# A side computation in two column halves, one matmul group earlier, and another order of token differences in a feed-forward stage

## The chip, the cores and the metric

The kernel runs on one core of a Trainium2 chip. The metric is the device time in microseconds of one execution. Its five instruction streams are TensorE (PE; its weight loads are listed as PEld), VectorE (DVE), ScalarE (ACT), GpSimd (POOL) and the queue that issues the loads (SP). They run side by side and meet only at semaphores.

## The reference

The reference is a two-layer diffusion block on 256 context and 512 latent tokens of width 1024. Layer 0 is neighbourhood attention and a dense SwiGLU, layer 1 a gated delta net and a mixture of experts. Each layer is modulated by a vector `silu(c) @ ada_w[layer] + ada_b[layer]`, for two condition vectors (`c` and `c_ctx`). The stage that the diff touches computes

```
def _swiglu(h, w_in, w_out):
    a, b = jnp.split(h @ w_in, 2, axis=-1)
    return (jax.nn.silu(a) * b) @ w_out
```

with a hidden width of 2816 (22 chunks of 128), for 768 tokens. Beside it the kernel computes most of layer 1's modulation, 44 of its 48 column groups of 128, which no instruction of the stage needs.

## The kernel before

The stage is `swiglu`. Tokens lie along the columns in two halves of 384, features on the 128 partitions. Both of its matrix products use a scheme with seven block products in place of eight. Each block product needs sums and differences of blocks, of tokens (T1 to T4, OT1 to OT4) and of weights.

**The loop (up projection).** 11 iterations with two bodies each make 22 bodies, one for a chunk of the hidden width. In a body:

- SP loads the chunk's weights (two DMAs of 512 KB) once the P4 product of two bodies before is done, and the slab of `ada_w` for this body (256 columns, 1 MB) once the sums of the body before are done.
- GpSimd makes four weight sums `s1` to `s4` of 128x512 for the next chunk (lines 1097 to 1102).
- TensorE runs the products in the order P1, P5, P6, P2, P7, P3, P4, each of four matmuls (line 1147; the trace shows two records for each). Between P3 and P4 stand four small matmuls with a matrix of ones (line 1173), which sum `acc` over its partitions, and after P4 one that turns the result (line 1181).
- VectorE first makes `acc`, the products of the slab with the two condition vectors summed over eight row blocks: two multiplications (line 1266) and 14 multiply-adds (line 1268), each 128x256. A pair waits for the pair before. Only then come its additions over P2, P7 and P3 (lines 1273, 1276, 1279), the product with P4 (line 1283), the modulation (line 1287) and the second product (line 1292).
- ScalarE copies P1, P5 and P6 out, applies silu and copies the four rows of sums.

VectorE and TensorE take their work in order, so VectorE begins the sums of a body after the previous body's line 1292. P4 needs the addition over P7 (`summed`).

**The output stage (down projection).** Four pairs of output column groups, each with seven products P1, P2, P5, P6, P3, P7, P4 of 11 matmuls (line 1190). For each pair GpSimd makes four weight sums of 128x1408 (lines 1121, 1123, 1126, 1130); here they are called sum 1 to sum 4. P5 needs sum 1, P6 sum 3, P3 sum 4. VectorE makes the token differences OT1 to OT4 once, each 128x4224 (lines 1312, 1314, 1318 for OT3, 1321 for OT4), and adds every product into the residual (`add`, line 1306). P6 needs OT2, P7 OT3, the last P4 OT4.

After the stage `reorder` and the next norm follow behind a barrier.

Of the kernel before, what the change touches and what calls it, by code (L numbers as in the profile page):

```python
# [202 lines left out]
def const(m, at, cols=P):  # L203
    return m.const[:, at:at + cols]
# [770 lines left out]
def swiglu(m):  # L975
# [18 lines left out]
    ada_in, = semaphores(m, "ffn", "ada_in")
# [6 lines left out]
    up = m.ring[:, 2 * SLOT:4 * SLOT]  # L1001
    T1, T2, T4 = (up[:, n * HK * HT:(n + 1) * HK * HT].rearrange("p (k t) -> p k t", k=HK) for n in range(3))
    T3 = m.H[:, 0:HK, HT:TOK]
    ada_slab = up[:, 3 * HK * HT:3 * HK * HT + ADA * KD * P].rearrange("p (k n) -> p k n", k=KD)
    acc = up[:, 3 * HK * HT + ADA * KD * P:3 * HK * HT + 3 * ADA * KD * P // 2].rearrange("p (v n) -> p v n", v=2)[:, :, 0:ADA * P]
    adaw = dram["ada_w"][1].rearrange("(k p) n -> p k n", p=P)
    wo = dram["ffn_w_out"][0].rearrange("(k p) n -> p k n", p=P)
    B = m.psum
# [22 lines left out]
    OT3 = G[:, 0:HF, HT:TOK]  # L1031
    buffers += [m.ht[:, O_T:O_T + QUARTER], cut(m, FK * TOK, QUARTER)]
    buffers = [b.rearrange("p (k n) -> p k n", k=HF) for b in buffers]
    buffer_in = list(out_in) + [w_in[0], w_in[1], ada_in]
    HELD = ((0, 1, 2, 3, 4), (5, 6, 4, 0, 1), (2, 3, 1, 5, 6), (4, 0, 6, 2, 3))
    UP_DONE = CREDIT + FK * len(UP)
    loads = {}
# [10 lines left out]
    with nc.Block() as block:  # L1048

        @block.sync  # L1050
        def _(sp):
            def body(i, c, first):
                if not first:
                    sp.wait_ge(product, done(i - 1, c, "P4"))
                    load_swiglu_chunk(m, sp, c, bass.ds(i * (CHUNKS * P) + c * P, P))
                sp.wait_ge(acc_ok, i * (CHUNKS * 2 * KD) + (c + 1) * 2 * KD)
                sp.dma_start(ada_slab, adaw[:, :, bass.ds(i * (CHUNKS * ADA * P) + (ADA_EARLY + c * ADA) * P, ADA * P)]).then_inc(ada_in, 16)

            for c in range(CHUNKS):
# [73 lines left out]
        def _(pe):  # L1133
# [7 lines left out]
            with pe.Fori(0, FK // CHUNKS) as i:  # L1141
                for c in range(CHUNKS):
                    x, y, z = B[3 * c], B[3 * c + 1], B[3 * c + 2]

                    def multiply(bank, w, t, first=True, last=True):
                        for k in range(HK):
                            mm = nc.tensor.matmul(bank[:, 0:HT], w[:, k, :], t[:, k, :], start=(first and k == 0), stop=(last and k == HK - 1),  # L1147
                                                  skip_group_check=True)
                        mm.then_inc(product, 1)

                    s1, s2, s3, s4 = (combined(c, n) for n in range(4))
                    pe.wait_ge(w_in[c], i * 32 + 32)
# [18 lines left out]
                    pe.wait_ge(copied, i * 8 + 4 * c + 4)
                    for n in range(2 * ADA):
                        mm = nc.tensor.matmul(B[6][32 * n:32 * n + 32, 0:P], ones32, acc[:, n % 2, n // 2 * P:(n // 2 + 1) * P], start=True, stop=True,
                                              skip_group_check=True)
                    mm.then_inc(ada_product, 1)
                    pe.wait_ge(tokens_ok, 3)
                    pe.wait_ge(summed, i * 6 + 3 * c + 6 + 2)
                    multiply(x, raw(c, 1, 1), T4, first=False)
                    pe.wait_ge(copied, i * 8 + 4 * c + 4 + 4)
                    pe.wait_ge(mod_sum, i * 2 + c + 1)  # L1180
                    nc.tensor.matmul(B[7][:, 0:2 * ADA], ada_rows, const(m, C_IDENT)[:, 0:P:32], start=True, stop=True).then_inc(ada_product, 1)

            for r in range(PAIRS):
                a, b, c, d, e = (buffers[n] for n in HELD[r])
# [59 lines left out]

        @block.vector
        def _(dve):
            dve.sem_inc(acc_ok, 2 * KD)
            lo, hi = slice(0, HT), slice(HT, TOK)
            nc.vector.tensor_tensor(T1, m.H[:, 0:HK, hi], m.H[:, 0:HK, lo], ALU.subtract).then_inc(tokens_ok, 1)
            dve.wait_ge(tokens_ok, 1)  # L1250
# [4 lines left out]
            with dve.Fori(0, FK // CHUNKS) as i:  # L1255
                for c in range(CHUNKS):
                    x, y, z = B[3 * c], B[3 * c + 1], B[3 * c + 2]
                    dve.wait_ge(ada_product, i * 4 + 2 * c + 1)
                    dve.wait_ge(ada_in, i * (16 * CHUNKS) + 16 * (c + 1))
                    for k in range(KD):  # L1260
                        if k:
                            dve.wait_ge(acc_ok, i * (CHUNKS * 2 * KD) + ((c + 1) * KD + k) * 2)
                        for vec in range(2):
                            out, by = acc[:, vec, :], m.sc[:, 2 * k + vec:2 * k + vec + 1]
                            if k == 0:
                                nc.vector.tensor_scalar(out, ada_slab[:, k, :], by, None, ALU.mult).then_inc(acc_ok, 1)
                            else:
                                nc.vector.scalar_tensor_tensor(out=out, in0=ada_slab[:, k, :], scalar=by, in1=out, op0=ALU.mult,  # L1268
                                                               op1=ALU.add).then_inc(acc_ok, 1)
# [43 lines left out]
            dve.wait_ge(tokens_ok, 4)  # L1313
            nc.vector.tensor_tensor(OT2, G[:, HF:FK, hi], OT1, ALU.subtract).then_inc(tokens_ok, 1)
            add(0, "P1")
            add(0, "P2")
            dve.wait_ge(weights_ok, 4 * FK + 3)
            nc.vector.tensor_tensor(OT3, G[:, HF:FK, hi], OT3, ALU.subtract).then_inc(tokens_ok, 1)
            add(0, "P5")
            dve.wait_ge(tokens_ok, 5)  # L1320
            nc.vector.tensor_tensor(OT4, G[:, HF:FK, lo], OT2, ALU.subtract).then_inc(tokens_ok, 1)
            for r in range(PAIRS):
                for name in OUT[3 if r == 0 else 0:]:
                    add(r, name)
                if r == 0:
                    dve.wait_ge(mod_sum, FK + 1)
                    for norm in range(2):
                        modulation_scale(m, 1, norm).then_inc(mod_scale, 1)
# [1357 lines left out]
```

## Time and profile before

| | |
|---|---|
| median of 3 runs | 2933.05 us (2932.93 to 2934.79) |
| the profiled execution | 2932.93 us, span 2930.9 us |
| mean granted TensorE clock | 0.958 of full speed |
| TensorE busy | 2728.1 us (93%) |
| VectorE busy | 1048.0 us (36%) |
| GpSimd busy | 520.1 us (18%) |
| feed-forward loop | 688.6 to 1112.4 us |
| output stage | 1112.4 to 1311.3 us |

The span runs from the first to the last instruction of the profiled execution; its time also holds what lies around the span. "Granted clock" is the share of TensorE's full speed that the chip allowed in a stretch; 1.00 is 2.4 GHz and 0.50 is 1.2 GHz.

### The profile page before, as it was taken

Reading aid. Unit: us, or ns where it says so; the run is one execution under the profiler, and the core shown is the slowest. Engines: PE = TensorE matmul, PEld = TensorE weight load, DVE = VectorE, ACT = ScalarE, POOL = GpSimd, SP = SyncE. Lnnn points to the kernel's source line nnn. Section 1 sums busy time; section 2 is a strip of 40 time slices with the busy share of each in tenths; the row PEclk is TensorE's granted clock in tenths of the full one; section 3 lists DMA queues with packets and bytes.
Section 4 is the critical chain, followed back from the end, with each engine's and each line's share of the span. In section 5 each row is a group of like instructions: output and inputs, shape, how many; then the busy total and the mean of one; then the engine's idle time right before and its main releaser. Section 6 shows DMA issues by size and latency. Waiting matters only on the chain. (4 is left out here: it accounts for less than half of the span.)

```text
span 2930.9 us, 46270 instructions
## 1 busy us (share of the span) xinstructions
PE 2728.1 (93%) x18862; PEld 1829.9 (62%) x18863; DVE 1048.0 (36%) x2314; ACT 644.9 (22%) x1362; POOL 520.1 (18%) x466
## 2 busy tenths in 40 slices
PE   6699999796999999987999999999886999999997
PEld 6355555453555555554776677766635887688774
DVE  5244544416776664012444344443402110010100
ACT  0344544302222220004223232232102111010000
POOL 0111111003332224211333122331100010000000
PEclk6899999898999999998999999999887999999999
DMA  6142241202333333100111101110018997495731
GB/s 222 45 121 63 63 126 42 89 1 86 102 113 114 114 117 82 49 11 22 31 31 31 30 2 31 31 30 9 7 52 301 348 321 221 159 296 163 251 108 29
DMA packets 309234, 297.73 MB, mean 102 GB/s; under 512 B 5712, under 2 KB 268880, under 8 KB 308944
## 3 DMA queue, kind: packets, MB, share of 16 engines
q1 hardware_dynamic: 303024, 273.30, 30.4%
q0 software_dynamic: 4896, 17.83, 2.3%
q10 hardware_dynamic: 1152, 4.19, 0.4%
q8 instruction: 133, 2.18, 0.3%
q14 instruction: 29, 0.24, 0.0%
HBM read 281.14 MB, written 12.58 MB: 100 GB/s over the span
## 5 line engine op out<-in xcount | busy, mean ns | idle before, releaser
L1601 PE MATMUL bank<-work,weight_ring 128*128 128x128 f32 (+1 forms) x2048 | 315.4, 317 | 6.1 <-ACT work L1651 6.1
L2014 PE MATMUL bank<-hidden,weight_ring 128*128 128x512 f32 (+1 forms) x768 | 310.2, 538 | 1.8 <-ACT work L2336 1.8
L1601 PEld LDWEIGHTS bank<-work,weight_ring 128*128 128x128 f32 x2048 | 291.8, 193 | 27.7 <-issue 8.1
L601 PE MATMUL bank<-weight_ring,hidden 128*128 128x384 f32 x760 | 266.5, 495 | 4.9 <-ACT work L730 4.6
L1147 PE MATMUL bank<-hidden,weight_ring 128*128 128x384 f32 x704 | 238.2, 492 | 18.4 <-issue 18.4
L1268 DVE SCALAR_TENSOR_TENSOR weight_ring<-weight_ring,silu_c 128x256 f32<-128x256 f32 x308 | 217.8, 748 | 5.5
L601 PEld LDWEIGHTS bank<-weight_ring,hidden 128*128 128x128 f32 x760 | 137.9, 191 | 109.0 <-ACT work L730 16.6
L1147 PEld LDWEIGHTS bank<-hidden,weight_ring 128*128 128x128 f32 x704 | 133.1, 192 | 107.2 <-issue 20.6
L2014 PEld LDWEIGHTS bank<-hidden,weight_ring 128*128 128x128 f32 x768 | 135.5, 190 | 82.8 <-issue 68.7
L1147 PE MATMUL bank<-weight_ring 128*128 128x384 f32 x528 | 182.4, 496 | 0.3 <-DVE work L1276 0.3
L1756 DVE TENSOR_TENSOR work<-work,bank 128x128 f32<-128x128 f32 (+1 forms) x88 | 29.7, 337 | 426.0 <-ACT work L1656 426.0
L938 PE MATMUL bank<-work,weight_ring 128*128 128x512 f32 (+1 forms) x384 | 143.3, 536 | 11.5 <-DMA weight_ring<-in_gdn_w_o 10.3
L1147 PEld LDWEIGHTS bank<-weight_ring 128*128 128x128 f32 x528 | 99.6, 192 | 70.1 <-issue 6.0
L2410 POOL TENSOR_TENSOR weight_ring<-work,constants 128x384 f32<-128x384 f32 x96 | 97.8, 1036 | 202.8 <-PE bank L2216 142.7
L938 PEld LDWEIGHTS bank<-work,weight_ring 128*128 128x128 f32 x384 | 74.7, 195 | 79.5 <-issue 65.6
L1656 ACT ACTIVATE work<-bank 128x128 f32<-128x128 f32 (+1 forms) x88 | 27.9, 317 | 409.7 <-PE bank L1601 409.7
L1601 PE MATMUL bank<-work 128*128 128x128 f32 (+1 forms) x768 | 117.1, 314 | 0.0
L1601 PEld LDWEIGHTS bank<-work 128*128 128x128 f32 x768 | 108.7, 191 | 7.4
L1616 PE MATMUL bank<-hidden,work 128*128 128x512 f32 x242 | 105.2, 592 | 0.0
L1616 PE MATMUL bank<-residual,work 128*128 128x512 f32 x242 | 105.2, 592 | 0.0
L2498 DVE SCALAR_TENSOR_TENSOR work<-work,weight_ring,bank 128x128 f32<-128x128 f32 x176 | 53.6, 345 | 141.3 <-PE bank L2053 141.3
L2488 DVE TENSOR_TENSOR weight_ring<-weight_ring,bank 64x128 f32<-64x128 f32 x192 | 54.8, 286 | 132.3 <-PE bank L2033 129.3
(330 smaller groups left out, 3775.5 us busy)
## 6 DMA issues: line engine op xcount, KB each, us to landing
weight_ring<-in_moe_w_in SPq DMA_DIRECT2D x64, 1024.0 KB, 10.4
weight_ring<-in_ada_w SPq DMA_DIRECT2D x38, 1024.0 KB, 5.2
weight_ring<-in_ffn_w_in SPq DMA_DIRECT2D x44, 512.0 KB, 4.9
hidden<-in_moe_w_out SPq DMA_DIRECT2D x8, 2816.0 KB, 10.5
residual<-in_moe_w_out SPq DMA_DIRECT2D x8, 2816.0 KB, 16.1
work<-in_moe_w_in SPq DMA_DIRECT2D x16, 1024.0 KB, 8.8
weight_ring<-in_na_w_qkv SPq DMA_DIRECT2D x24, 512.0 KB, 7.7
weight_ring<-in_gdn_w_qkv SPq DMA_DIRECT2D x24, 512.0 KB, 5.4
```

The source lines that it names most:

```text
L601: mm = nc.tensor.matmul(m.psum[6][:, 0:3 * P], m.H[:, k, t * P:(t + 1) * P], weights(u)[:, k, :], start=(k == 0), stop=(k == KD - 1))
L938: mm = nc.tensor.matmul(m.psum[2 * (g % 4) + b][:, 0:t1 - t0], ws[:, k, (g % 4) * P:(g % 4 + 1) * P], m.O[:, k, t0 - m.O_first:t1 - m.O_fi ...
L1147: mm = nc.tensor.matmul(bank[:, 0:HT], w[:, k, :], t[:, k, :], start=(first and k == 0), stop=(last and k == HK - 1), skip_group_check=True)
L1268: nc.vector.scalar_tensor_tensor(out=out, in0=ada_slab[:, k, :], scalar=by, in1=out, op0=ALU.mult, op1=ALU.add).then_inc(acc_ok, 1)
L1601: mm = nc.tensor.matmul(B[c % 4][:, ab * HALF:ab * HALF + N], w[:, ab, k, (c % 2) * P:(c % 2 + 1) * P], XG[:, k, 0:N], start=(k == 0), sto ...
L1616: mm = nc.tensor.matmul(B[Y_BANKS[half][b]][:, :], GT[:, k, b * P:(b + 1) * P], out_pieces[half][:, k, :], start=(k == 0), stop=(k == EK - 1))
L1656: nc.scalar.activation(sa[:, c % 2, 0:N], B[c % 4][:, 0:N], ACT.Silu).then_inc(silu_ok, 1)
L1756: nc.vector.tensor_tensor(GT[:, c, 0:N], sa[:, c % 2, 0:N], B[c % 4][:, HALF:HALF + N], ALU.mult).then_inc(gated, 1)
L2014: mm = nc.tensor.matmul(B[b][:, c0:c0 + t1 - t0], W[:, s, k, :], m.H[:, k, t0:t1], start=(k == 0), stop=(k == KD - 1))
L2410: nc.gpsimd.tensor_tensor(AM[:, of(d), :], A[:, of(d), :], same(const(m, lev[d] + l * CH, CH), TILES), ALU.mult)\
L2488: nc.vector.tensor_tensor(cu[c, n, :], cu[c, n, :], B[SCAN + d][c, 0:P], ALU.subtract)\
L2498: nc.vector.scalar_tensor_tensor(out=state[:, d, :], in0=state[:, d, :], scalar=chunk_eg[:, half, n:n + 1], in1=B[SCAN + d][:, P:2 * P], o ...
```

## The change

Three things change.

1. The slab of `ada_w` becomes two slabs of 128 columns, each with its own DMA and its own semaphore (`ada_in0`, `ada_in1`), and `acc` gets a separate part for each. VectorE makes the sums of half 0 and then those of half 1, so 16 instructions of 256 columns become 32 of 128.
2. TensorE's small matmuls over `acc` move from behind P3 to ahead of it, and the one that turns the result from behind P4 to ahead of it.
3. In the output stage OT4 is made ahead of the addition of P2; OT3 no longer waits for GpSimd's sum 3; the two modulation scales move from behind the first pair to behind OT3; and TensorE waits for OT3 and OT4 together, ahead of P7.

```
             def body(i, c, first):
...
-                sp.wait_ge(acc_ok, i * (CHUNKS * 2 * KD) + (c + 1) * 2 * KD)
-                sp.dma_start(ada_slab, adaw[:, :, bass.ds(i * (CHUNKS * ADA * P) + (ADA_EARLY + c * ADA) * P, ADA * P)]).then_inc(ada_in, 16)
+                for g in range(ADA):
+                    sp.wait_ge(acc_ok, i * (CHUNKS * ADA * 2 * KD) + (c * ADA + g + 1) * 2 * KD)
+                    sp.dma_start(ada_slabs[:, g], adaw[:, :, bass.ds(i * (CHUNKS * ADA * P) + (ADA_EARLY + c * ADA + g) * P, P)])\
+                        .then_inc(ada_in[g], 16)
...
                     multiply(x, s3, T3, first=False, last=False)

+                    pe.wait_ge(acc_ok, i * (CHUNKS * ADA * 2 * KD) + (c + 2) * ADA * 2 * KD)
+                    pe.wait_ge(copied, i * 8 + 4 * c + 4)
+                    for n in range(2 * ADA):
+                        mm = nc.tensor.matmul(B[6][32 * n:32 * n + 32, 0:P], ones32, acc[:, n // 2, n % 2, :], start=True, stop=True,
+                                              skip_group_check=True)
+                    mm.then_inc(ada_product, 1)
                     pe.wait_ge(weights_ok, i * 8 + 4 * c + 4)
                     multiply(y, s4, m.H[:, HK:KD, HT:TOK], first=False)
-                    pe.wait_ge(acc_ok, i * (CHUNKS * 2 * KD) + (c + 2) * 2 * KD)
...
-                    mm.then_inc(ada_product, 1)
+                    pe.wait_ge(copied, i * 8 + 4 * c + 4 + 4)
+                    pe.wait_ge(mod_sum, i * 2 + c + 1)
+                    nc.tensor.matmul(B[7][:, 0:2 * ADA], ada_rows, const(m, C_IDENT)[:, 0:P:32], start=True, stop=True).then_inc(ada_product, 1)
                     pe.wait_ge(tokens_ok, 3)
                     pe.wait_ge(summed, i * 6 + 3 * c + 6 + 2)
                     multiply(x, raw(c, 1, 1), T4, first=False)
...
-                pe.wait_ge(tokens_ok, 6)
+                pe.wait_ge(tokens_ok, 7)
...
-                pe.wait_ge(tokens_ok, 7)
...
-                    dve.wait_ge(ada_in, i * (16 * CHUNKS) + 16 * (c + 1))
-                    for k in range(KD):
...
+                    for g in range(ADA):
+                        dve.wait_ge(ada_in[g], i * (16 * CHUNKS) + 16 * (c + 1))
+                        for k in range(KD):
...
+                                out, by = acc[:, g, vec, :], m.sc[:, 2 * k + vec:2 * k + vec + 1]
...
             add(0, "P1")
-            add(0, "P2")
-            dve.wait_ge(weights_ok, 4 * FK + 3)
-            nc.vector.tensor_tensor(OT3, G[:, HF:FK, hi], OT3, ALU.subtract).then_inc(tokens_ok, 1)
-            add(0, "P5")
             dve.wait_ge(tokens_ok, 5)
             nc.vector.tensor_tensor(OT4, G[:, HF:FK, lo], OT2, ALU.subtract).then_inc(tokens_ok, 1)
+            add(0, "P2")
+            nc.vector.tensor_tensor(OT3, G[:, HF:FK, hi], OT3, ALU.subtract).then_inc(tokens_ok, 1)
+            dve.wait_ge(mod_sum, FK + 1)
+            for norm in range(2):
+                modulation_scale(m, 1, norm).then_inc(mod_scale, 1)
```

TensorE's order in the second half of a body, before. The first two rows are P7, the next two P3, then the small matmuls, P4 and the turning matmul:

```order
L1147 MATMUL bank<-hidden,weight_ring 128x384 [waits ffn_copied]
L1147 MATMUL bank<-hidden,weight_ring 128x384 x3
L1168 REGISTER_ALU
L1147 MATMUL bank<-hidden,weight_ring 128x384 [waits ffn_weights_ok]
L1147 MATMUL bank<-hidden,weight_ring 128x384 x3
L1173 MATMUL bank<-weight_ring,constants 32x128 [waits ffn_copied,ffn_acc_ok]
L1173 MATMUL bank<-weight_ring,constants 32x128 x3
L1177 ISA [waits ffn_tokens_ok]
L1147 MATMUL bank<-weight_ring 128x384 [waits ffn_summed]
L1147 MATMUL bank<-weight_ring 128x384 x3
L1179 REGISTER_ALU
L1180 ISA [waits ffn_copied]
```

And in the changed kernel, whose multiply line is 1149, from P7 again:

```order
L1149 MATMUL bank<-hidden,weight_ring 128x384 [waits ffn_copied]
L1149 MATMUL bank<-hidden,weight_ring 128x384 x3
L1170 ISA
L1171 REGISTER_ALU [waits ffn_acc_ok]
L1173 MATMUL bank<-weight_ring,constants 32x128 [waits ffn_copied]
L1173 MATMUL bank<-weight_ring,constants 32x128 x3
L1149 MATMUL bank<-hidden,weight_ring 128x384 [waits ffn_weights_ok]
L1149 MATMUL bank<-hidden,weight_ring 128x384 x3
L1178 REGISTER_ALU
L1179 ISA [waits ffn_copied]
L1180 MATMUL bank<-constants,work 128x4 [waits ffn_mod_sum]
```

The wait for `acc_ok` stood behind P3 and now stands ahead of it, and P3 is queued behind it.

VectorE's order at the start of the output stage, before. The 128x4224 rows are OT1, OT2 and OT4, the 128x11x384 row is OT3, and the rows of line 1306 add P1, P2 and P5:

```order
L1312 TENSOR_TENSOR hidden<-work 128x4224 [waits ffn_gated,ffn_product]
L1314 TENSOR_TENSOR weight_ring<-work,hidden 128x4224 [waits ffn_tokens_ok]
L1306 SCALAR_TENSOR_TENSOR residual<-bank,modulation,residual 128x256 [waits ffn_product]
L1306 SCALAR_TENSOR_TENSOR residual<-bank,modulation,residual 128x128
L1306 SCALAR_TENSOR_TENSOR residual<-bank,modulation,residual 128x256 [waits ffn_added,ffn_product]
L1306 SCALAR_TENSOR_TENSOR residual<-bank,modulation,residual 128x128
L1318 TENSOR_TENSOR work<-work 128x11x384 [waits ffn_weights_ok]
L1306 SCALAR_TENSOR_TENSOR residual<-bank,modulation,residual 128x384 [waits ffn_added,ffn_product]
L1321 TENSOR_TENSOR weight_ring<-work,weight_ring 128x4224 [waits ffn_tokens_ok]
```

And in the changed kernel, where the additions have line 1308, OT4 line 1319 and OT3 line 1321:

```order
L1314 TENSOR_TENSOR hidden<-work 128x4224 [waits ffn_gated,ffn_product]
L1316 TENSOR_TENSOR weight_ring<-work,hidden 128x4224 [waits ffn_tokens_ok]
L1308 SCALAR_TENSOR_TENSOR residual<-bank,modulation,residual 128x256 [waits ffn_product]
L1308 SCALAR_TENSOR_TENSOR residual<-bank,modulation,residual 128x128
L1319 TENSOR_TENSOR weight_ring<-work,weight_ring 128x4224 [waits ffn_tokens_ok]
L1308 SCALAR_TENSOR_TENSOR residual<-bank,modulation,residual 128x256 [waits ffn_added,ffn_product]
L1308 SCALAR_TENSOR_TENSOR residual<-bank,modulation,residual 128x128
L1321 TENSOR_TENSOR work<-work 128x11x384
L223 SCALAR_TENSOR_TENSOR modulation_scale<-modulation,small_inputs 128x16 [waits ffn_mod_sum]
L223 SCALAR_TENSOR_TENSOR modulation_scale<-modulation,small_inputs 128x16
```

OT4 moved from behind the addition of P5 to behind that of P1, and OT3 lost its wait for `weights_ok`.

## Rows read from the trace of the kernel before

**Rows 1.** The page: an engine's busy time, share of the span, instructions.

```profile
PE 2728.1 (93%) x18862; PEld 1829.9 (62%) x18863; DVE 1048.0 (36%) x2314; ACT 644.9 (22%) x1362; POOL 520.1 (18%) x466
```

**Rows 2.** TensorE's waits, 680 to 1320 us: waiting line, waited for, total, times, longest.

```profile
PE bank L1173 <- DVE weight_ring L1268: 4.1, 1, 4.1
```

**Rows 3.** Busy time by stretch: PE, PEld, DVE, ACT, POOL, then granted clock, DMA.

```profile
746.00:784.00 38.00, 38.00 (x134) 22.07 (x133) 26.68 (x46) 8.06 (x14) 11.26 (x9) 1.00 0.37 110
```

**Rows 4.** Timeline of TensorE, body 10: start, duration, what, in brackets idle before.

```profile
886.38 2.83 PE L1147 MATMUL bank<-hidden,weight_ring 128*128 128x384 f32 x8
...
894.20 7.90 PE L1147 MATMUL bank<-hidden,weight_ring 128*128 128x384 f32 x24
902.03 0.42 PE L1173 MATMUL bank<-weight_ring,constants 128*32 128x128 f32 x8
...
905.21 2.83 PE L1147 MATMUL bank<-hidden,weight_ring 128*128 128x384 f32 x8
```

**Rows 5.** Timeline of VectorE, the sums of body 10.

```profile
887.58 0.62 DVE L1266 TENSOR_SCALAR weight_ring<-weight_ring,silu_c 128x256 f32<-128x256 f32 x2
888.23 10.17 DVE L1268 SCALAR_TENSOR_TENSOR weight_ring<-weight_ring,silu_c 128x256 f32<-128x256 f32 x14
```

**Rows 6.** Timeline of GpSimd, first and last of body 10's four sums.

```profile
892.41 1.49 POOL L1097 TENSOR_TENSOR weight_ring<-weight_ring 128x512 f32<-128x512 f32 x1 [13.53 <-DMA weight_ring<-in_ffn_w_in]
...
896.67 1.45 POOL L1102 TENSOR_TENSOR weight_ring<-weight_ring 128x512 f32<-128x512 f32 x1
```

**Rows 7.** Timeline of VectorE, the last body's multiply-adds.

```profile
1095.43 6.38 DVE L1268 SCALAR_TENSOR_TENSOR weight_ring<-weight_ring,silu_c 128x256 f32<-128x256 f32 x14
```

**Rows 8.** Timeline of VectorE, two multiply-adds in a row, 256 and 128 columns.

```profile
737.57 0.88 DVE L1268 SCALAR_TENSOR_TENSOR weight_ring<-weight_ring,silu_c 128x256 f32<-128x256 f32 x2
...
1443.30 0.61 DVE L2498 SCALAR_TENSOR_TENSOR work<-work,weight_ring,bank 128x128 f32<-128x128 f32 x2 [3.47 <-PE bank L2053]
```

**Rows 9.** Timeline of the first body.

```profile
697.23 13.22 DVE L1268 SCALAR_TENSOR_TENSOR weight_ring<-weight_ring,silu_c 128x256 f32<-128x256 f32 x14
...
704.67 1.44 POOL L1102 TENSOR_TENSOR weight_ring<-weight_ring 128x512 f32<-128x512 f32 x1
...
698.50 7.90 PE L1147 MATMUL bank<-hidden,weight_ring 128*128 128x384 f32 x24
710.51 0.66 PE L1173 MATMUL bank<-weight_ring,constants 128*32 128x128 f32 x8 [4.10 <-DVE weight_ring L1268]
...
716.85 2.83 PE L1147 MATMUL bank<-hidden,weight_ring 128*128 128x384 f32 x8
```

**Rows 10.** Busy time by stretch, and TensorE's timeline ahead of two of them.

```profile
711.00:716.00 5.00, 4.73 (x11) 2.52 (x8) 0.84 (x2) 1.15 (x3) 0.00 (x0) 0.50 0.66 210
...
2116.00:2120.00 4.00, 3.21 (x16) 2.96 (x15) 0.34 (x2) 1.29 (x2) 0.00 (x0) 0.52 0.00 0
...
2228.00:2231.00 3.00, 3.00 (x28) 2.80 (x27) 0.61 (x6) 3.00 (x8) 0.00 (x0) 1.00 1.03 405
...
2115.74 1.52 PE L2079 MATMUL bank<-constants,work 128*128 128x1 f32 x8 [2.09 <-ACT work L2293]
...
2227.71 2.12 PE L1553 MATMUL bank<-constants,residual 128*128 128x128 f32 x16 [1.79 <-ACT work L1637]
```

**Rows 11.** Timeline of the output stage's first pair.

```profile
1118.40 4.56 DVE L1314 TENSOR_TENSOR weight_ring<-work,hidden 128x4224 f32<-128x4224 f32 x1
1119.62 6.36 POOL L1121 TENSOR_TENSOR weight_ring<-weight_ring 128x1408 f32<-128x1408 f32 x1 [33.13 <-DMA weight_ring<-in_ffn_w_out]
...
1132.49 4.56 DVE L1318 TENSOR_TENSOR work<-work 128x4224 f32<-128x4224 f32 x1 [4.85 <-POOL weight_ring L1126]
1132.53 7.54 POOL L1130 TENSOR_TENSOR weight_ring<-weight_ring 128x1408 f32<-128x1408 f32 x1
1133.78 7.26 PE L1190 MATMUL bank<-weight_ring 128*128 128x384 f32 x22
...
1137.49 6.99 DVE L1321 TENSOR_TENSOR weight_ring<-work,weight_ring 128x4224 f32<-128x4224 f32 x1
```

More of the change, by code:

```diff
@@ L993, in swiglu @@
         m, "ffn", "product gated silu_ok added acc_ok mod_sum mod_scale copied weights_ok tokens_ok late_ok summed ada_product")
[L994 removed]
+    ada_in = semaphores(m, "ffn", "ada_in0 ada_in1")
     ADA = 2
@@ L1003, in swiglu @@
     T3 = m.H[:, 0:HK, HT:TOK]
-    ada_slab = up[:, 3 * HK * HT:3 * HK * HT + ADA * KD * P].rearrange("p (k n) -> p k n", k=KD)
-    acc = up[:, 3 * HK * HT + ADA * KD * P:3 * HK * HT + 3 * ADA * KD * P // 2].rearrange("p (v n) -> p v n", v=2)[:, :, 0:ADA * P]
+    ada_slabs = up[:, 3 * HK * HT:3 * HK * HT + 2 * KD * P].rearrange("p (g k n) -> p g k n", g=2, k=KD)
+    acc = up[:, 3 * HK * HT + 2 * KD * P:3 * HK * HT + 2 * KD * P + 2 * ADA * P].rearrange("p (g v n) -> p g v n", g=ADA, v=2)
     adaw = dram["ada_w"][1].rearrange("(k p) n -> p k n", p=P)
@@ L1033, in swiglu @@
     buffers = [b.rearrange("p (k n) -> p k n", k=HF) for b in buffers]
-    buffer_in = list(out_in) + [w_in[0], w_in[1], ada_in]
+    buffer_in = list(out_in) + [w_in[0], w_in[1], ada_in[0]]
     HELD = ((0, 1, 2, 3, 4), (5, 6, 4, 0, 1), (2, 3, 1, 5, 6), (4, 0, 6, 2, 3))
@@ L1166, in _ @@
                     multiply(x, s3, T3, first=False, last=False)
+                    pe.wait_ge(acc_ok, i * (CHUNKS * ADA * 2 * KD) + (c + 2) * ADA * 2 * KD)
[4 more added lines that the diff above has]
+                    mm.then_inc(ada_product, 1)
                     pe.wait_ge(weights_ok, i * 8 + 4 * c + 4)
                     multiply(y, s4, m.H[:, HK:KD, HT:TOK], first=False)
-                    pe.wait_ge(acc_ok, i * (CHUNKS * 2 * KD) + (c + 2) * 2 * KD)
[L1171 to L1174, printed above, removed]
-                    mm.then_inc(ada_product, 1)
+                    pe.wait_ge(copied, i * 8 + 4 * c + 4 + 4)
+                    pe.wait_ge(mod_sum, i * 2 + c + 1)
+                    nc.tensor.matmul(B[7][:, 0:2 * ADA], ada_rows, const(m, C_IDENT)[:, 0:P:32], start=True, stop=True).then_inc(ada_product, 1)
                     pe.wait_ge(tokens_ok, 3)
@@ L1178, in _ @@
                     multiply(x, raw(c, 1, 1), T4, first=False)
-                    pe.wait_ge(copied, i * 8 + 4 * c + 4 + 4)
-                    pe.wait_ge(mod_sum, i * 2 + c + 1)
-                    nc.tensor.matmul(B[7][:, 0:2 * ADA], ada_rows, const(m, C_IDENT)[:, 0:P:32], start=True, stop=True).then_inc(ada_product, 1)
             for r in range(PAIRS):
@@ L1246, in _ @@
         def _(dve):
-            dve.sem_inc(acc_ok, 2 * KD)
+            dve.sem_inc(acc_ok, ADA * 2 * KD)
             lo, hi = slice(0, HT), slice(HT, TOK)
@@ L1258, in _ @@
                     dve.wait_ge(ada_product, i * 4 + 2 * c + 1)
-                    dve.wait_ge(ada_in, i * (16 * CHUNKS) + 16 * (c + 1))
-                    for k in range(KD):
[L1261 to L1269, printed above, removed]
+                    for g in range(ADA):
+                        dve.wait_ge(ada_in[g], i * (16 * CHUNKS) + 16 * (c + 1))
+                        for k in range(KD):
+                            if k:
+                                dve.wait_ge(acc_ok, i * (CHUNKS * ADA * 2 * KD) + (((c + 1) * ADA + g) * KD + k) * 2)
+                            for vec in range(2):
+                                out, by = acc[:, g, vec, :], m.sc[:, 2 * k + vec:2 * k + vec + 1]
+                                if k == 0:
+                                    nc.vector.tensor_scalar(out, ada_slabs[:, g, k, :], by, None, ALU.mult).then_inc(acc_ok, 1)
+                                else:
+                                    nc.vector.scalar_tensor_tensor(out=out, in0=ada_slabs[:, g, k, :], scalar=by, in1=out, op0=ALU.mult,
+                                                                   op1=ALU.add).then_inc(acc_ok, 1)
                     dve.wait_ge(product, done(i, c, "P2"))
@@ L1315, in _ @@
             add(0, "P1")
-            add(0, "P2")
-            dve.wait_ge(weights_ok, 4 * FK + 3)
-            nc.vector.tensor_tensor(OT3, G[:, HF:FK, hi], OT3, ALU.subtract).then_inc(tokens_ok, 1)
-            add(0, "P5")
             dve.wait_ge(tokens_ok, 5)
             nc.vector.tensor_tensor(OT4, G[:, HF:FK, lo], OT2, ALU.subtract).then_inc(tokens_ok, 1)
+            add(0, "P2")
[3 more added lines that the diff above has]
+                modulation_scale(m, 1, norm).then_inc(mod_scale, 1)
             for r in range(PAIRS):
-                for name in OUT[3 if r == 0 else 0:]:
+                for name in OUT[2 if r == 0 else 0:]:
                     add(r, name)
[L1325 to L1328, printed above, removed]
 def reorder(m):
```

## The prediction, made before the changed kernel ran

> **What bounds the kernel now.** I read the page first: TensorE is busy for 93% of the span [rows 1], so a change to one stage counts only where it makes TensorE wait or stop waiting. The diff touches the feed-forward stage alone, so I then listed TensorE's waits there. From 680 to 1320 us only one wait inside the stage is worth naming: 4.1 us in the first body of the loop, for VectorE's sums [rows 2]. The table of stretches shows TensorE busy for all of 38.00 us in the steady loop, at granted clock 1.00 [rows 3]. The question is therefore how much slack each feeder has, and that is read from one body.
>
> I call the start of a body's P1 zero. Body 10 starts at 886.38 and the next at 905.21, so the period is 18.83 us. Its block of P2, P7 and P3 starts at 894.20, lasts 7.90 for three multiplies, and the ones-matmuls start at 902.03, +15.65 [rows 4]. P7 thus ends one third of the block before that, at about +13.05. On VectorE the sums begin at 887.58 (+1.20) and end at 888.23 + 10.17 = 898.40 (+12.02) [rows 5]. Today the matmuls over `acc` come at +15.65, so the sums have 3.6 us of slack. GpSimd's four weight sums lie from 892.41 to 898.12, inside VectorE's sums [rows 6].
>
> **Part 1, the sums in two halves.** 16 instructions of 256 columns become 32 of 128. In the last body GpSimd has nothing to do, and there 14 accumulating instructions take 6.38 us [rows 7]; with the first two (0.65) the whole takes 7.0. In the body above it takes 10.82, so GpSimd costs 3.8 us: a VectorE instruction with both tensors in SBUF waits for a whole GpSimd sum and the other way round, one of each in turn (the large tiles of [rows 11] show it plainly, part 4). Two 256-column instructions in a row cover 0.88 us, two 128-column ones of the same kind, one operand in PSUM, 0.61 [rows 8], which is 0.135 less for each. A dependent pair takes 0.91 at 256 columns (6.38 over seven) and so 0.65 at 128. Now 14 such pairs make 9.1 and the two opening pairs about 0.4 each (0.65 less 0.27): 9.8 us, 2.8 more than 7.0. GpSimd's four sums hold the tensors as long as before, whatever width waits beside them, so I keep 3.8; bounds 3.3 (GpSimd waits 0.14 less at each turn) and 4.4 (GpSimd's whole stretch of 5.7 less the four 128-column instructions, 0.33 each, that get a turn in it). Total 13.6 us, bounds 13.1 and 14.2.
>
> The Trainium skill, "VectorE: DVE Perf Modes", section on the TRN2 errata, gives an SBUF instruction 58 cycles plus one per column. By an estimate from it the two forms would take 0.19 and 0.33 us, and the halving would add only 1.0 us; its advice to keep tiles wide speaks against the change all the same. The trace disagrees on the size: its fixed part is larger, so its 2.8 us is used.
>
> **Part 2, the matmuls over `acc` move ahead of P3.** Their deadline falls from +15.65 to +13.05. The sums now end at 1.20 + 13.6 = +14.8; in the first body TensorE followed them by 0.06 (697.23 + 13.22 = 710.45, then 710.51) [rows 9]. TensorE therefore waits until +14.86, 1.8 us in a body, and everything behind it in its queue (P3, the small matmul, P4) waits too. Nothing takes that back: VectorE can begin the next sums only after the products that follow P4, still +1.20 of the next body, and TensorE has no other work queued. The period becomes 14.86 plus the remaining 5.8 (18.83 less 13.05), 20.65 us. The bounds of the sums give waits of 1.3 and 2.4. GpSimd's sums lie in bodies 1 to 20; in the last one the halves end at +11.0 and nothing waits. 20 x 1.8 = **36 us**, bounds 26 and 48.
>
> The ada matmul that moves ahead of P4 only trades places; its copy on ScalarE has P3's 2.6 us to hide in. The extra DMA issue and the 512 KB loads cost nothing: each half lands while the previous sums or P3 and P4 run, and is wanted over 7 us after its slab became free. If that cover went, a late slab would lengthen the sums one to one.
>
> **Part 3, the first body.** GpSimd runs without a pause to 704.67 + 1.44 = 706.1, and from there VectorE needed 4.35 us, nine instructions, so seven had got through [rows 9]. Again about seven of now 32 get through, and 25 remain: 7.9 us, with GpSimd done some 0.8 earlier because it waits for shorter instructions: 713.3. P7 ends at 698.50 + 2/3 of 7.90 = 703.8. The 4.1 us wait becomes 9.5. After the wait the granted clock is 0.50, the 1.2 GHz level, from 711 to 716 [rows 10], which is why 3.2 us of matmuls took 6.34 (710.51 to 716.85). Now 5.8 us of them follow; I take 2.5 us lost to that level (bounds 1.6 and 3.5). Next body at 713.35 + 5.8 + 2.5 = 721.6 against 716.85: **+4.8**, bounds 3.5 and 6.
>
> **Part 4, the first pair of the output stage.** Here OT4 moves ahead of the P2 addition, and OT3 no longer waits for GpSimd's third sum. The rows show the same taking of turns with large tiles [rows 11]: GpSimd's sum at 1119.62 takes 6.36 us, ending 3.02 after VectorE's OT2 (1118.40 + 4.56 = 1122.96); the one at 1132.53 takes 7.54, ending 3.0 after OT3; and OT4 at 1137.49 takes 6.99, ending 4.4 after GpSimd. With holds of 3.02 and 4.5 the new order gives: sum 1 ends 1125.98; OT4, ready at 1123.65 (the P1 addition takes 0.7, two instructions by the widths of [rows 8]), takes its turn to 1130.5; sum 2 to 1133.55; OT3, ready at 1131.3, to 1138.1; sum 3 to 1141.1. P6 needs sum 3 and starts today at 1133.78. It starts at 1141.2, **7.4 us** later, and TensorE is otherwise full here. Its clock falls after such a wait too: 2.4 us as in part 3 (bounds 1.6 and 3.5). Sum 4 then ends at 1144.2, under P6. Moving the two modulation scales and merging the token waits costs nothing (two tiny instructions of VectorE under P6, and OT3 and OT4 are both there before P7). Part 4: **+9.8**, bounds 9 and 11; zero if the turns fall otherwise.
>
> **Sum.** 36 + 4.8 + 9.8 = 50.6: 2932.93 + 50.6 = **2984 us**. The profiled execution (2932.93, span 2930.9) stands 0.1 below the median of the runs shown, so nothing is corrected.
>
> **Rivals.**
> 1. *The clock falls in the loop's waits too.* For: a wait of 2.09 us was followed by a mean clock of 0.52, one of 1.79 us by 1.00 [rows 10]; between them the rows decide nothing. Against: 1.8 is the length that did not lower it. If it falls in each body, at up to 1.7 us a time, 2984 + 34 = 3018. If only in some: 2990 to 3005.
> 2. *The output stage hides its part.* For: a GpSimd sum that is ready when VectorE lets go might be served ahead of OT4. Against: sum 2 depends on sum 1 and cannot be ready. 2984 - 10 = 2974.
> 3. *The sums grow by only 1 us*, because the fixed cost of an instruction is mostly hidden behind the one before. They would end at +13.0 and no body waits; the first costs about 2, since its 25 late instructions take 1 to 2 us less: 2933 + 2 + 10 = 2945. Against: the fixed part left between two instructions can be read, 0.61 for two of 128 against 0.88 for two of 256 [rows 8].
> 4. *The two engines stop excluding each other, because a 128-column instruction is short enough to pass.* It decides at 2.0 us of the 3.8 (sums of 11.8 meet +13.05). With none of it left the sums take 9.8: no wait in the loop, in the first body they end at 704.4, TensorE waits 0.6 and keeps its clock, the next body starts near 710.3, 6.5 us earlier, and part 4 is gone: 2926, faster. Against: the widest and the narrowest instructions in the rows behave alike, and part 4's are untouched by the halving.
>
> **Chances.** Forecast 0.72, with 2970 to 2998 as its own range (the loop's 36 give or take 10, the rest at about its middle). Rival 1 0.12, rival 2 0.07, rival 3 0.04, rival 4 0.03, other things 0.02. The range 2962 to 3010 leaves out rivals 3 and 4, the full form of rival 1 and the far tails. A measurement of this kernel tells about 0.2%, 6 us, from no change: faster 0.02, within it 0.03, slower 0.95.
>
> **What would show it.** In the changed profile's list of waits TensorE's small matmuls over `acc` wait for VectorE's accumulation some 21 times, 1.8 us each and 9.5 once. The period of a body is 20.65, VectorE's 28 accumulations take about 13 with four of them stretched to over a microsecond, and the last body has no wait. In the first pair of the output stage P6 waits 7.4 us for GpSimd's third sum. The granted clock stays at 1.00 in the loop's middle. I am wrong if the period stays at 18.8 (the sums were hidden), if it is well above 21 (the clock or a slab's landing), or if P6 follows P5 at once.

## The result and the profile after

The changed kernel takes 3003.89 us (median of 4 runs, 3001.93 to 3005.49), the kernel of before beside it 2932.99 us. The ratio is 1.0241, with a 95% interval of 1.0223 to 1.0259: slower, as forecast, by 71 us where 51 were forecast. 3003.89 lies within the range of 2962 to 3010, but outside the forecast's own 2970 to 2998. The profiled execution took 3001.37 us with a span of 2999.5, which is 68.6 over the 2930.9 of before; the terms below add up to that span.

The first line of the changed kernel's page, against [rows 1]:

```profile
PE 2741.2 (91%) x18862; PEld 1836.3 (61%) x18863; DVE 1111.0 (37%) x2666; ACT 643.4 (21%) x1362; POOL 517.0 (17%) x466
```

TensorE has the same 18862 matmuls and 13.1 us more busy time; 11.7 of it are seven stretches of matmuls at a lower clock, six in the loop (1.69 us each) and P6 of the output stage (1.6). VectorE has 352 instructions and 63 us more. Neither engine is much fuller; most of the loss is waiting. TensorE's list of waits (waiting line, what it waited for, total, times, longest), 680 to 1400 us, against [rows 2]:

```profile
PE bank L1173 <- DVE weight_ring L1270: 53.1, 21, 10.0
PE bank L1149 <- issue: 18.4, 1, 18.4
PE bank L367 <- POOL work L359: 8.2, 1, 8.2
PE bank L1192 <- issue: 7.2, 1, 7.2
```

The first line was one wait of 4.1 us. It is now 21 waits: 10.0 in the first body and 43.1 in bodies 1 to 20, 2.15 each. The last line is new, and is P6 of the first output pair. The other two were there before the change.

TensorE's timeline (start, duration, what, in brackets idle before): the wait in the first body, against [rows 9]; then one body of the loop, against [rows 4]; then the start of P6:

```profile
713.25 0.65 PE L1173 MATMUL bank<-weight_ring,constants 128*32 128x128 f32 x8 [9.95 <-DVE weight_ring L1270]
713.83 5.49 PE L1149 MATMUL bank<-hidden,weight_ring 128*128 128x384 f32 x8
...
938.01 2.74 PE L1149 MATMUL bank<-hidden,weight_ring 128*128 128x384 f32 x8
940.59 5.32 PE L1149 MATMUL bank<-weight_ring 128*128 128x384 f32 x16
945.75 5.32 PE L1149 MATMUL bank<-hidden,weight_ring 128*128 128x384 f32 x16
953.16 0.43 PE L1173 MATMUL bank<-weight_ring,constants 128*32 128x128 f32 x8 [2.09 <-DVE weight_ring L1270]
959.01 2.74 PE L1149 MATMUL bank<-hidden,weight_ring 128*128 128x384 f32 x8
...
974.24 0.43 PE L1173 MATMUL bank<-weight_ring,constants 128*32 128x128 f32 x8 [2.17 <-DVE weight_ring L1270]
974.60 4.54 PE L1149 MATMUL bank<-hidden,weight_ring 128*128 128x384 f32 x8
...
1200.99 8.87 PE L1192 MATMUL bank<-weight_ring 128*128 128x384 f32 x22 [7.21 <-issue]
```

The body from 938.01 to 959.01 takes 21.00 us where one took 18.84. The ones-matmuls wait 2.09 us right behind P7. In the next body a wait of 2.17 us is followed by a P3 of 4.54 us in place of 2.85 (974.60): the clock has fallen. The same body on the two feeding engines, against [rows 5] and [rows 6]; the two lines with 14 multiply-adds are the two halves, and the last five lines are from the output stage, against [rows 11]:

```profile
939.35 0.48 DVE L1268 TENSOR_SCALAR weight_ring<-weight_ring,silu_c 128x128 f32<-128x128 f32 x2
939.86 4.51 DVE L1270 SCALAR_TENSOR_TENSOR weight_ring<-weight_ring,silu_c 128x128 f32<-128x128 f32 x14
944.18 1.32 POOL L1099 TENSOR_TENSOR weight_ring<-weight_ring 128x512 f32<-128x512 f32 x1 [15.81 <-DMA weight_ring<-in_ffn_w_in]
944.29 1.48 DVE L1268 TENSOR_SCALAR weight_ring<-weight_ring,silu_c 128x128 f32<-128x128 f32 x2
945.81 7.30 DVE L1270 SCALAR_TENSOR_TENSOR weight_ring<-weight_ring,silu_c 128x128 f32<-128x128 f32 x14
948.13 1.31 POOL L1104 TENSOR_TENSOR weight_ring<-weight_ring 128x512 f32<-128x512 f32 x1
...
1182.94 0.74 DVE L1308 SCALAR_TENSOR_TENSOR residual<-bank,modulation,residual 128x256 f32<-128x256 f32 x2
1183.59 6.86 DVE L1319 TENSOR_TENSOR weight_ring<-work,weight_ring 128x4224 f32<-128x4224 f32 x1
1186.11 7.36 POOL L1125 TENSOR_TENSOR weight_ring<-weight_ring 128x1408 f32<-128x1408 f32 x1
1193.55 7.34 POOL L1128 TENSOR_TENSOR weight_ring<-weight_ring 128x1408 f32<-128x1408 f32 x1
1197.81 3.20 DVE L223 SCALAR_TENSOR_TENSOR modulation_scale<-modulation,small_inputs 128x16 f32<-128x16 f32 x2
```

The first half runs alone: 4.51 us for 14 multiply-adds. The second meets GpSimd's four sums (944.18 to 949.44) and takes 7.30. The sums last from 939.35 to 953.11, 13.76 us, and TensorE follows at 953.16. In the output stage GpSimd's sums 2 and 3 take 7.36 and 7.34 us where one alone took 3.16 before the change, since each waits for one of VectorE's large tiles, and P6 starts at 1200.99, when sum 3 ends (1200.89).

Busy time by stretch (PE, PEld, DVE, ACT, POOL, then the granted clock and DMA), against [rows 3]: two bodies, a longer one, and a stretch of it at half the full clock.

```profile
917.00:938.00 21.00, 18.82 (x67) 10.87 (x66) 15.78 (x38) 5.20 (x8) 5.18 (x4) 1.00 0.35 100
938.00:959.00 21.00, 18.91 (x67) 10.94 (x66) 15.76 (x38) 2.64 (x6) 5.19 (x4) 1.00 0.35 100
959.00:981.80 22.80, 20.63 (x68) 11.79 (x67) 15.76 (x38) 5.20 (x8) 5.20 (x4) 0.93 0.32 92
975.40:978.80 3.40, 3.40 (x7) 1.89 (x6) 0.00 (x0) 0.00 (x0) 0.00 (x0) 0.50 0.52 152
```

From body 3 on, each third body (3, 6, 9, 12, 15, 18) takes 22.7 to 22.8 us: six times 1.7, 10.2 us. The waits ahead of the clock's six falls are 2.10 to 2.18 us long, and those of the other bodies 2.09 to 2.19. Bodies 1 and 2 have longer ones, 2.22 and 2.47 us, and the granted clock stays at 1.00 behind them.

| stretch | before | after | difference | forecast |
|---|---|---|---|---|
| first body | 28.25 | 33.83 | 5.6 | 4.8 |
| bodies 1 to 20 | 376.73 | 431.44 | 54.7 | 36 |
| first output pair, P1 to P3 | 28.46 | 37.36 | 8.9 | 9.8 |
| sum | | | 69.2 | 50.6 |

(From TensorE's timeline; bodies 1 to 20 are those between the first body and the last, which takes 18.84 us in both kernels. The 0.6 us by which the sum exceeds the span's 68.6 lies outside the stage.)

### The profile page after: what moved, and what is told of

Read it like the earlier page. It is cut to its first block and busy times, and to the rows that moved or that the text cites. A ratio compares the mean times of both kernels' runs of the same rounds, so it can differ in the third digit from the quotient of the medians.

```text
span 2999.5 us, 46854 instructions
## 1 busy us (share of the span) xinstructions
PE 2741.2 (91%) x18862; PEld 1836.3 (61%) x18863; DVE 1111.0 (37%) x2666; ACT 643.4 (21%) x1362; POOL 517.0 (17%) x466
## 3 DMA queue, kind: packets, MB, share of 16 engines
q8 instruction: 133, 2.18, 0.3%
## 5 line engine op out<-in xcount | busy, mean ns | idle before, releaser
L1149 PE MATMUL bank<-hidden,weight_ring 128*128 128x384 f32 x704 | 254.9, 513 | 18.4 <-issue 18.4
L1270 DVE SCALAR_TENSOR_TENSOR weight_ring<-weight_ring,silu_c 128x128 f32<-128x128 f32 x616 | 252.2, 450 | 10.9
```

The lines of the kernel that those rows point to most:

```text
L1270: nc.vector.scalar_tensor_tensor(out=out, in0=ada_slabs[:, g, k, :], scalar=by, in1=out, op0=ALU.mult, op1=ALU.add).then_inc(acc_ok, 1)
```

## The experiments

The first four ran beside 22 runs of the kernel before (median 2932.19), the last three beside 15 (median 2932.07).

**e1: the halves alone.** Part 1 without the new place of the matmuls.

Against the changed kernel (P3 goes back ahead of the small matmuls, P4 ahead of the turning one; the output stage is that of before as well):

```
                     multiply(x, s3, T3, first=False, last=False)

+                    pe.wait_ge(weights_ok, i * 8 + 4 * c + 4)
+                    multiply(y, s4, m.H[:, HK:KD, HT:TOK], first=False)
                     pe.wait_ge(acc_ok, i * (CHUNKS * ADA * 2 * KD) + (c + 2) * ADA * 2 * KD)
...
-                    pe.wait_ge(weights_ok, i * 8 + 4 * c + 4)
-                    multiply(y, s4, m.H[:, HK:KD, HT:TOK], first=False)
+                    pe.wait_ge(tokens_ok, 3)
+                    pe.wait_ge(summed, i * 6 + 3 * c + 6 + 2)
+                    multiply(x, raw(c, 1, 1), T4, first=False)
...
```

> Part 1 alone: the sums in two halves of 128 columns, but the ones-matmuls stay behind P3 and the turning matmul behind P4, and the output stage is that of before. My theory (only both parts together cost, because the halved sums end later than the new place of the matmuls but not later than the old one): the sums take 13.76 us as in the changed kernel and end at about +14.95 of a body, before +15.65; the period stays within 0.1 or 0.2 of 18.84 (the addition over P7 now ends at about +16.05, where P4 wants it); the first body costs about 3 us; in all 2935 to 2940. Rival (the halves cost by themselves, wherever the matmuls stand, through more instructions, narrower loads or a lower clock): the period grows to about 21, the time to some 2990.

Measured: 2934.95 us (10 runs, 2921.09 to 2939.41), ratio 1.0003 (0.9991 to 1.0016), which does not tell it from no change. VectorE's and TensorE's timeline of one body (body 11, which starts at 909.38):

```profile
910.58 0.48 DVE L1269 TENSOR_SCALAR weight_ring<-weight_ring,silu_c 128x128 f32<-128x128 f32 x2
911.10 4.51 DVE L1271 SCALAR_TENSOR_TENSOR weight_ring<-weight_ring,silu_c 128x128 f32<-128x128 f32 x14
917.07 7.29 DVE L1271 SCALAR_TENSOR_TENSOR weight_ring<-weight_ring,silu_c 128x128 f32<-128x128 f32 x14
924.74 0.55 DVE L1279 TENSOR_TENSOR work<-work,bank 128x384 f32<-128x384 f32 x1
925.04 0.43 PE L1175 MATMUL bank<-weight_ring,constants 128*32 128x128 f32 x8
```

The sums take the same 13.8 us and end at 924.36, 0.7 ahead of the ones-matmuls, which wait for nothing. Most periods are 18.84; five bodies take up to 0.3 longer, where the sums or the addition over P7 come a little late. The first body is 3.2 us longer, bodies 1 to 20 together 0.8. VectorE's 2.9 us more in each body cost next to nothing here, so the halves alone are not the cause.

**e2: the move alone.** Part 2 on the kernel of before, whose sums stay 256 columns wide.

```
                     multiply(x, s3, T3, first=False, last=False)

-                    pe.wait_ge(weights_ok, i * 8 + 4 * c + 4)
-                    multiply(y, s4, m.H[:, HK:KD, HT:TOK], first=False)
                     pe.wait_ge(acc_ok, i * (CHUNKS * 2 * KD) + (c + 2) * 2 * KD)
...
+                    pe.wait_ge(weights_ok, i * 8 + 4 * c + 4)
+                    multiply(y, s4, m.H[:, HK:KD, HT:TOK], first=False)
...
```

> Part 2 alone: the ones-matmuls ahead of P3 and the turning matmul ahead of P4, with the sums of before (16 instructions of 256 columns) and the output stage of before. My theory: the sums end at 1.34 + 10.83 = +12.2, ahead of P7's end at about +13.05, so no body of the loop waits and the period stays 18.84; in the first body TensorE waits from 703.8 to 710.5 instead of from 706.4 and has 5.8 us of matmuls behind it at a lower clock: about 2.5 us more. In all 2935 to 2937. Rival (the place itself costs, by the longer issue around the small matmuls or the lost 0.14 between P4 and P1): 0.14 to 0.5 us a body, 2939 to 2947.

Measured: 2935.75 us, ratio 1.0015 (1.0005 to 1.0024). TensorE's timeline of a body:

```profile
887.95 2.74 PE L1147 MATMUL bank<-hidden,weight_ring 128*128 128x384 f32 x8
895.68 5.32 PE L1147 MATMUL bank<-hidden,weight_ring 128*128 128x384 f32 x16
900.94 0.43 PE L1171 MATMUL bank<-weight_ring,constants 128*32 128x128 f32 x8
906.78 1.45 PE L1147 MATMUL bank<-hidden,weight_ring 128*128 128x384 f32 x4
```

All periods are 18.84 (887.95 to 906.78), with the ones-matmuls at +12.99 and no wait before them. That is the deadline of the changed kernel. The first body is 2.3 us longer. In bodies 1 to 20 one edit alone costs 0.8 us and the other nothing; the 54.7 us come only from both.

**e3: the output stage alone** on the kernel of before.

```
             add(0, "P1")
-            add(0, "P2")
-            dve.wait_ge(weights_ok, 4 * FK + 3)
-            nc.vector.tensor_tensor(OT3, G[:, HF:FK, hi], OT3, ALU.subtract).then_inc(tokens_ok, 1)
-            add(0, "P5")
             dve.wait_ge(tokens_ok, 5)
             nc.vector.tensor_tensor(OT4, G[:, HF:FK, lo], OT2, ALU.subtract).then_inc(tokens_ok, 1)
+            add(0, "P2")
+            nc.vector.tensor_tensor(OT3, G[:, HF:FK, hi], OT3, ALU.subtract).then_inc(tokens_ok, 1)
...
```

> Part 4 alone: the new order of the output stage on the kernel of before. My theory (VectorE and GpSimd take turns with their large tiles and OT4 and OT3 push GpSimd's third sum back): P6 waits 7.3 us and runs at the lower clock for 1.6 more: 2933 + 8.9 = 2942. Rival (in the changed kernel P6 was late because of something that the slower loop left behind): no wait, 2933.

Measured: 2942.43 us, ratio 1.0038 (1.0024 to 1.0052). P6 in TensorE's timeline:

```profile
1143.88 10.23 PE L1190 MATMUL bank<-weight_ring 128*128 128x384 f32 x22 [6.99 <-issue]
```

The wait is 7.0 us (7.3 was expected), close to the changed kernel's 7.2, whatever the loop did. P6 takes 10.23 us in place of 7.26, so the clock's part is 3.0 here, where 1.6 was expected from the changed kernel (8.87).

**e4: GpSimd later.** The changed kernel, with GpSimd's sums behind VectorE's.

```
+            pool.wait_ge(acc_ok, 2 * ADA * 2 * KD)
             body(0, 1)
             with pool.Fori(1, FK // CHUNKS) as i:
                 for c in range(CHUNKS):
+                    pool.wait_ge(acc_ok, i * (CHUNKS * ADA * 2 * KD) + (c + 1) * ADA * 2 * KD)
                     body(i, c)
```

> The changed kernel, but GpSimd begins the weight sums of the next body only when VectorE's sums of this body are done. My theory (3.8 us of the sums are GpSimd's turns): the sums fall from 13.76 to 9.97 us, as in the last body, end at about +11.3, no body of the loop waits, no clock falls there and the period is 18.84; the first body costs 1 us over the kernel of before and the output stage 8.9: about 2943. Rival (the long sums come from the loads that land beside them, or from the instructions' own cost): the sums stay near 13.8 and the time near 3004, or more, since the weight sums are later.

Measured: 2942.02 us, ratio 1.0034 (1.0021 to 1.0046). One body (it starts at 905.76) on the three engines:

```profile
907.10 0.48 DVE L1270 TENSOR_SCALAR weight_ring<-weight_ring,silu_c 128x128 f32<-128x128 f32 x2
907.62 4.51 DVE L1272 SCALAR_TENSOR_TENSOR weight_ring<-weight_ring,silu_c 128x128 f32<-128x128 f32 x14
912.56 4.51 DVE L1272 SCALAR_TENSOR_TENSOR weight_ring<-weight_ring,silu_c 128x128 f32<-128x128 f32 x14
917.32 1.27 POOL L1099 TENSOR_TENSOR weight_ring<-weight_ring 128x512 f32<-128x512 f32 x1 [13.85 <-DVE weight_ring L1272]
918.75 0.43 PE L1175 MATMUL bank<-weight_ring,constants 128*32 128x128 f32 x8
924.60 0.81 PE L1151 MATMUL bank<-hidden,weight_ring 128*128 128x384 f32 x2
```

Both halves now take 4.51 us, the sums 9.97, and every period is 18.84. Loads still land during the second half (from 914 to 916 us the DMA share is 0.76), so they do not make it long. GpSimd's turns are therefore the 3.8 us, and without them the loss of bodies 1 to 20 is gone, though both edits are in.

**e5: filler.** Three unused matmuls between P7 and the wait.

```
+                    for n in range(3):
+                        nc.tensor.matmul(B[6][:, P:P + HT], raw(c, 0, 0)[:, n, :], m.H[:, n, 0:HT], start=True, stop=True,
+                                         skip_group_check=True)
```

> The changed kernel with three further 384-column matmuls in every body, between P7 and the wait for the sums; their result is used by nothing. They fill 1.92 of the 2.1 us that TensorE waits. My theory (every third body takes 22.7 instead of 21.0 us because the wait lets TensorE's clock fall): the wait of a body shrinks to 0.2 us, all bodies take 21.0 to 21.1, the granted clock stays 1.00, and the kernel gets FASTER by the six times 1.7 us, 10 us: about 2994. Rival (the long bodies have another cause): they stay, 3004. Second rival (more work costs): 3004 plus up to 38.

Measured: 2991.29 us, 12.6 under the changed kernel, which was timed on another occasion; the profiled executions are 9.8 apart (2991.53 and 3001.37). The ratio to before is 1.0212 (1.0196 to 1.0228). This interval just overlaps that of the changed kernel (1.0223 to 1.0259), but no run of the one reaches the other: the four here take 2990.52 to 2998.18 us. Busy time of the loop by stretch, and its waits:

```profile
721.00:1142.00 421.00, 416.59 (x1441) 241.50 (x1440) 315.65 (x760) 78.46 (x140) 104.19 (x80) 1.00 0.35 100
```

```profile
PE bank L1176 <- DVE weight_ring L1273: 4.4, 20, 0.4
```

66 more matmuls make the kernel faster, by about the expected 10 us. Bodies 1 to 20 take 421.25 us in place of 431.44, 10.2 less, the granted clock is 1.00 throughout, and no body is above 21.21. So the six long bodies are the clock, and the other 44.5 us are the late sums.

**e6: the first body of the kernel before.** One line is added.

```
+            pool.wait_ge(acc_ok, 2 * 2 * KD)
             body(0, 1)
```

> The kernel of before, but GpSimd begins the weight sums for body 1 only when VectorE's sums of body 0 are done; nothing else is changed. My theory (GpSimd's turns stretch those sums and so make TensorE's only wait in the loop): VectorE's sums, free of GpSimd from 700.5 on, end near 706.3 instead of 710.45, so the 4.1 us wait goes and with it the half-rate stretch behind it (3.1 us): about 2926, 0.2% under the kernel of before. Rival (the weight sums are now late): P5 of body 1 waits for GpSimd, gain below 2 us, 2931 or more.

Measured: 2924.77 us (11 runs), ratio 0.9974 (0.9965 to 0.9983): faster than both kernels. The first body's timeline, against [rows 9]:

```profile
696.14 9.43 DVE L1269 SCALAR_TENSOR_TENSOR weight_ring<-weight_ring,silu_c 128x256 f32<-128x256 f32 x14
697.23 7.90 PE L1148 MATMUL bank<-hidden,weight_ring 128*128 128x384 f32 x24
705.63 0.43 PE L1174 MATMUL bank<-weight_ring,constants 128*32 128x128 f32 x8 [0.50 <-DVE weight_ring L1269]
705.65 1.28 POOL L1097 TENSOR_TENSOR weight_ring<-weight_ring 128x512 f32<-128x512 f32 x1 [6.25 <-DVE weight_ring L1269]
706.55 2.85 PE L1148 MATMUL bank<-weight_ring 128*128 128x384 f32 x8 [0.50 <-DVE work L1277]
709.38 2.83 PE L1148 MATMUL bank<-hidden,weight_ring 128*128 128x384 f32 x8
```

The 14 multiply-adds take 9.43 us in place of 13.22. The 4.1 us wait is 0.5, and P4 behind it, after another 0.50, runs at the full clock (2.85). The body takes 21.9 us in place of 28.25, 6.4 less.

**e7: OT3 waits again**, OT4 keeps its new place.

```
+            dve.wait_ge(weights_ok, 4 * FK + 3)
             nc.vector.tensor_tensor(OT3, G[:, HF:FK, hi], OT3, ALU.subtract).then_inc(tokens_ok, 1)
```

> The changed kernel with one wait put back: OT3 again waits for GpSimd's third sum; OT4 keeps its new place. My theory (turns): OT4 still pushes GpSimd's second sum back by 4.5 us, but sum 3 follows it at once, so P6 waits 2.9 us instead of 7.2; the clock may still fall behind it. 2999 to 3001. Rival (OT4's move alone makes the whole wait): 3004. Second rival (the lost wait of OT3 makes all of it): P6 does not wait, 2995.

Measured: 2995.19 us, ratio 1.0219 (1.0203 to 1.0234), under the expected 2999. The time alone would fit the second rival (2995, P6 does not wait); the trace does not, for P6 waits. The output stage's first pair:

```profile
1181.32 6.87 DVE L1319 TENSOR_TENSOR weight_ring<-work,weight_ring 128x4224 f32<-128x4224 f32 x1
1183.86 7.36 POOL L1125 TENSOR_TENSOR weight_ring<-weight_ring 128x1408 f32<-128x1408 f32 x1
1191.29 3.15 POOL L1128 TENSOR_TENSOR weight_ring<-weight_ring 128x1408 f32<-128x1408 f32 x1
1194.54 9.03 PE L1192 MATMUL bank<-weight_ring 128*128 128x384 f32 x22 [3.02 <-issue]
```

Sum 3 takes 3.15 us in place of 7.34, and P6 waits 3.0 in place of 7.2: OT4's move gives 3, OT3's lost wait 4.2. The clock falls after the short wait as well (9.03). P1 to P3 takes 33.33 us, 4.0 less than in the changed kernel. Of the profiled executions' 6.4 us (2994.93 against 3001.37) 2.6 lie ahead of the stage, whose first matmul starts at 685.62 and not at 688.23. The first body is 1.5 us shorter (32.34), and bodies 1 to 20 are 1.8 longer, since the clock fell in body 1 too: seven long bodies in place of six. The expectation named the clock but not this scatter, and what makes it was not tried.

## Why the forecast was right in kind and 20 us short

- **Part 1, the sums.** 13.6 us was forecast, 13.76 measured. The pair of multiply-adds is as worked out, 0.65 us (4.51 for seven pairs). The opening pair takes 0.51, not 0.4. GpSimd's turns cost 3.8 (13.76 less the 9.97 of e4), at either width; one of the four falls on the second half's opening pair (1.48 us in place of 0.48), so the 28 multiply-adds take 11.8 us and not the "about 13" of the signs. By the estimate from the errata in "VectorE: DVE Perf Modes" of the Trainium skill, with 58 cycles an instruction, the sums would have grown by 1.0 us; they grew by 2.94.
- **Part 2, the deadline. The first term that was too small.** The wait was forecast as 1.8 us. In the body shown the small matmuls start at +15.15 and not at the +12.99 of e2, so the body is 2.16 longer (the list of waits shows 2.15 on average). Three small errors point the same way: 0.16 from the sums; 0.06 from the deadline, read as a third of a block; and 0.14 from a step the forecast passed over. It said that the turning matmul "only trades places" and kept the sums' start at +1.20. But that matmul stood between P4 and the next P1. With it gone, P1 follows P4 at once, while VectorE still begins after P4, now at +1.34. That makes 20 x 0.36 = 7.2 of the missing 18.7 us in the loop. The waits alone, 43 us, lie within part 2's bounds of 26 to 48; with the clock the loop's 54.7 do not.
- **The clock in the loop. The step that failed.** The forecast took none and gave its fall the chance 0.12. Its reason was a wait of 1.8 us, next to the row that kept the clock (1.79); the real waits, 2.09 us and more, are like the row that lost it (2.09) [rows 10]. Whether waits of 1.8 us would have kept the clock is not shown, as no run had them: e5 kept it with waits of 0.4 us and less. What came is the rival's partial form, which the text put at 2990 to 3005: six bodies of 22.7 us, 10.2 us in all (e5). Why it is one body in three rather than all stays open. The length of the wait alone does not decide it: the waits in the long and the short bodies from body 3 on are alike (2.10 to 2.18 and 2.09 to 2.19), body 2 kept the clock behind 2.47, and in e7 body 1 lost it behind 2.20.
- The remaining 1.3 us of the loop are 0.5 in bodies 1 and 2 (21.13 and 21.38 us), whose sums last 13.88 and 14.04, and some 0.08 in many of the others, which take 21.07 to 21.09.
- **Part 3.** The first wait was forecast as 9.5 us and is 9.95; the sums end at 713.1 (forecast 713.3), with the stage starting 0.4 earlier. Behind the wait the 5.8 us of matmuls took 8.8 (713.25 to the next P1 at 722.06), so the clock took 3.0 where 2.5 was set. The body grew by 5.6, not 4.8.
- **Part 4.** A wait of 7.4 was forecast, 7.2 came; the clock took 1.6 where 2.4 was set. The turns went as worked out, to a few tenths of a microsecond. The two modulation scales ran beside sum 3 (1197.81 to 1201.01) and not under P6; P6 waited for sum 3 all the same. With 8.9 us the part lies just under its bounds of 9 to 11.
- **Rivals.** The second (the output stage hides its part) fell by the changed kernel's wait of 7.2 us and by e3, the third by the sums' growth of 2.94 us, the fourth by the 3.8 us that GpSimd still cost. "The granted clock stays at 1.00 in the loop's middle", one of the signs given, did not hold: 0.93 in the long bodies, whose 22.7 us are also "well above 21", one of its signs of being wrong.
- **The timed runs.** By the medians e1, e2 and e3 add 2.8, 3.6 and 10.2 us over their runs of before, 17 together; the change adds 71. The difference of 54 is what the two edits in the loop cost only together.
- **Luck.** The measured time lies in the stated range because the range left room for the first rival's partial form. The sum itself was 20 us short, since every part but the output stage came out too small.

## What to carry to other kernels

Slack belongs to a pair: work that takes longer and a consumer that moves earlier each fit into 3.6 us, and together overran it by 2.2 in each body, so look up both ends before either edit. When a wait is worked out, compare it with waits in the trace that lowered the clock and that did not, and widen the range by that term where they lie as close as 1.79 and 2.09 us: the clock's part here was 10 us that the sum did not hold. And where VectorE and GpSimd both work on tensors in SBUF, place GpSimd's instructions where VectorE is idle or works on PSUM: one wait of GpSimd in the first body gave the old kernel 0.26%.

## What the runs showed of the hardware

- VectorE and GpSimd took turns at every size seen here. Four sums of GpSimd cost VectorE's chain 3.8 us with instructions of 256 columns and of 128. At 4224 columns a VectorE tile that meets GpSimd takes 6.86 us in place of 4.56. Two modulation scales of 16 columns, behind GpSimd's sum 3, take 3.2 us. Additions with one operand in PSUM beside GpSimd keep their 0.74. "SBUF — State Buffer" of the Trainium skill, section "Who interferes with whom", says that a VectorE instruction with two inputs in SBUF contends with a GpSimd instruction that reads SBUF, and one with a single input there does not, outside its modes with two ports; these rows agree. The two multiplications with one tensor from SBUF that open the second half did wait beside GpSimd (1.48 us in place of 0.48); whether they ran in such a mode the trace does not show.
- TensorE's granted clock fell to 0.50 after waits of 2.10 to 2.18 us in one body of three, and not after equal waits in the others, nor after one of 2.47; in the loop with 0.2 to 0.4 us of waiting (e5) it never fell.
- More matmuls made the kernel faster (e5): 1.9 us of unused work in a wait that was there anyway kept the granted clock at 1.00.
